# A two-layer hybrid backbone on 8 cores: another order for the first loads, and modulation taken in pieces

### Which function is being tuned?

```python
def trunk_layer(x, mod, states, p, pos):
    sh1, sc1, g1, sh2, sc2, g2 = jnp.split(mod[:, None, :].astype(x.dtype), 6, axis=-1)
    h = rmsnorm(x, p['norm1_g']) * (1.0 + sc1) + sh1
    mix, new_states = mixer(h, states, p, pos)       # retention, SSD and RG-LRU head groups, output projection
    x = x + g1 * mix
    h = rmsnorm(x, p['norm2_g']) * (1.0 + sc2) + sh2
    x = x + g2 * conv_ffn(h, p)
    return x, new_states

for l in range(DEPTH):                                # DEPTH = 2
    ...
    mod_ctx = (jax.nn.silu(c_ctx) @ w_ada[l] + b_ada[l])[None, :]
    mod_lat = jax.nn.silu(c) @ w_ada[l] + b_ada[l]
    xp, (sr, ss, sl) = trunk_layer(xp, mod_ctx, zero_states, p, None)
    xs, _ = trunk_layer(xs, mod_lat, (state_ret[:, l], ...), p, (rows, cols))
y_prompt, y_sample = rmsnorm(xp, final_norm_g), rmsnorm(xs, final_norm_g)
```

### Which lines change?

SyncE issues the first half of x ahead of all else, then cT, pk, ctab and the second half. The small tables (flags, s0lru, pkf, cmat, rope, the first states) wait until the fourth w_ada piece has landed, and the second group's x until ScalarE's first SiLU of the g projection. GpSimd issues the four w_ada pieces and the v and k weights at once, with no wait, ahead of its first memset. Shift and scale are made in parts, each with its own semaphore, the pieces' products go to banks 7, 7, 6 and 5, hT tiles wait for their half of the scale only, and the first v projection waits tile by tile.

```diff
         def sp_program(e):
             q = Lane(e)
-            for kc in range(8):
-                e.dma_start(out=cTf[:, kc, :], in_=cT_d[kc * 128:(kc + 1) * 128, :]).then_inc(*tick("ld_cT", kc, by=16))
-            for l in range(L):
-                e.dma_start(out=pk[:, l, :], in_=pk_d[l]).then_inc(*tick("ld_pk", l, by=16))
             for tb in range(2):
                 for kc in range(8):
                     e.dma_start(out=xT[:, kc, tb * 512:(tb + 1) * 512], in_=xT_d[kc * 128:(kc + 1) * 128, tb * 512:(tb + 1) * 512]).then_inc(*tick(f"ld_x0{tb}", kc, by=16))
                 if tb == 0:
+                    for kc in range(8):
+                        e.dma_start(out=cTf[:, kc, :], in_=cT_d[kc * 128:(kc + 1) * 128, :]).then_inc(*tick("ld_cT", kc, by=16))
+                    for l in range(L):
+                        e.dma_start(out=pk[:, l, :], in_=pk_d[l]).then_inc(*tick("ld_pk", l, by=16))
                     e.dma_start(out=ctab[:], in_=ctab_d).then_inc(*tick("ld_tab", 0, by=16))
+            q.wait_ge(*at(f"w{slot_of[3]}", 3))
             e.dma_start(out=flags[:], in_=flags_d).then_inc(*tick("ld_c", "flags", by=16))
...
                 if (l, g) == (0, 0):
+                    q.wait_ge(*at("act_rg", l, g, 0))
                     for kc in range(8):
                         e.dma_start(out=xT[:, kc, 1024:1536], ...)
...
-                    q.wait_ge(*at("dve_ada", 0, 0))
+                    q.wait_ge(*at("dve_ada", 0, 3))
...
-                    if pi == 0 and c % 4 == 0:
-                        q.wait_ge(*at("act_h", l, 0, 1, c // 4, 7))
+                    if pi == 0 and c == 4:
+                        q.wait_ge(*at("act_h", l, 0, 1, 1, 7))
...
                     for kc in range(8):
+                        if i == 0:
+                            q.wait_ge(*at("act_h", l, 0, 1, 0, kc))
...
-                        pe_ada(q, e, 0, piece, 7)
+                        pe_ada(q, e, 0, piece, (7, 7, 6, 5)[piece])
...
-            q.wait_ge(*at("dve_mod", 0, 8))
             for tb in range(2):
                 for kc in range(8):
+                    q.wait_ge(*at("dve_scale", kc // 4))
...
                     if (tb, kc) == (0, 4) and k == (0, 0, 1):
                         dve_tables_end(q, e, 0)
-                        dve_mod(q, e, 0, 0, 4, 7)
+                        dve_shift(q, e, 0, 2, 7)
+                        dve_shift(q, e, 2, 3, 6)
+                        dve_scale(q, e, 0)
+                    if (tb, kc) == (1, 0) and k == (0, 0, 1):
+                        dve_shift(q, e, 3, 4, 5)
+                        dve_scale(q, e, 1)
...
+        def dve_shift(q, e, p0, p1, bank):
+            c = slice(p0 * 4, p1 * 4)
+            q.wait_ge(*at("pe_ada", "piece", place[0, 0, ("ada", p1 - 1)]))
+            e.tensor_tensor(out=modT[:, 0, c, :], in0=ps[bank][...], in1=bc(pk[...]), op=ALU.add).then_inc(*tick("dve_ada", 0, p0))
+
+        def dve_scale(q, e, half):
+            k4 = slice(half * 4, half * 4 + 4)
+            q.wait_ge(*at("dve_ada", 0, 2 + half))
+            e.tensor_scalar(out=A1[:, 0, k4], in0=modT[...], scalar1=1.0, scalar2=None, op0=ALU.add)...
+            e.tensor_tensor(out=A1[:, 0, k4], in0=A1[:, 0, k4], in1=bc(pk[...]), op=ALU.mult).then_inc(*tick("dve_scale", half))
...
         def pool_program(e):
...
+            load_next(q, e, 4)
+            load_free(q, e, -1)
             e.memset(ap=bufs[0].ret.KTp[:].bitcast(F32), constant=0.0)
-            q.wait_ge(*at("ld_tab", 0))
-            load_next(q, e, 1)
-            q.wait_ge(*at("ld_x01", 7))
-            load_next(q, e, 3)
-            q.wait_ge(*at("w3", 0))
-            load_free(q, e, -1)
```

More of the change, by code:

```diff
@@ L1651, in dve_norm @@
                     e.tensor_tensor(out=bufs3[2][:, kc % 4, :], in0=xT[:, kc, t0:t0 + 512], in1=bufs3[1][:, tb, :], op=ALU.mult).then_inc(*tick("dve_tmpx", *k, tb, kc))
+        def dve_shift(q, e, p0, p1, bank):
+            c = slice(p0 * 4, p1 * 4)
+            q.wait_ge(*at("pe_ada", "piece", place[0, 0, ("ada", p1 - 1)]))
+            e.tensor_tensor(out=modT[:, 0, c, :], in0=ps[bank][:, p0 * 8:p1 * 8].rearrange("p (a b) -> p a b", b=2), in1=bc(pk[:, 0, PK_BADA + p0 * 4:PK_BADA + p1 * 4].unsqueeze(2), [128, (p1 - p0) * 4, 2]), op=ALU.add).then_inc(*tick("dve_ada", 0, p0))
+        def dve_scale(q, e, half):
+            k4 = slice(half * 4, half * 4 + 4)
+            q.wait_ge(*at("dve_ada", 0, 2 + half))
+            e.tensor_scalar(out=A1[:, 0, k4], in0=modT[:, 0, 8 + half * 4:12 + half * 4, :], scalar1=1.0, scalar2=None, op0=ALU.add).then_inc(*tick("dve_ada", 0, "s", half))
+            q.wait_ge(*at("dve_ada", 0, "s", half))
+            e.tensor_tensor(out=A1[:, 0, k4], in0=A1[:, 0, k4], in1=bc(pk[:, 0, PK_N1 + half * 4:PK_N1 + half * 4 + 4].unsqueeze(2), [128, 4, 2]), op=ALU.mult).then_inc(*tick("dve_scale", half))
         def dve_mod(q, e, l, p0, p1, bank):
```

### Where does the old version spend its time?

How to read it: one execution, slowest core, us unless ns; L and a number is a source line. 1 busy time by engine, 2 the same in 40 slices (tenths; PEclk the granted TensorE clock), 3 DMA queues, 4 the chain that set the end, 5 groups by cost and what they waited for, 6 DMA issues and landing times.

```text
span 1827.0 us, 29960 instructions; the slowest of 8 cores (1784.2 to 1827.0 us)
## 1 busy us (share of the span) xinstructions
PE 1438.1 (79%) x10338; PEld 946.9 (52%) x10338; DVE 1242.0 (68%) x1896; ACT 930.6 (51%) x1582; POOL 358.1 (20%) x398
## 2 busy tenths in 40 slices
PE   2577755679998987689897685557999898769997
PEld 0244543438885553348644453333888554435853
DVE  2576677748996356739868657874999625764954
ACT  4374753455554455335647476345555446534551
POOL 2431017500001102310033100850000020331000
PEclk8788976789999989889999898788999998889977
DMA  9830254782223522099642125426231352209773
GB/s 197 162 68 14 50 94 103 139 138 48 55 48 68 96 46 45 20 155 170 115 86 59 23 50 91 109 53 130 47 71 33 69 105 50 43 9 161 139 127 138
DMA packets 48228, 156.52 MB, mean 86 GB/s; under 512 B 13648, under 2 KB 21712, under 8 KB 38352
## 3 DMA queue, kind: packets, MB, share of 16 engines
q0 software_dynamic: 25344, 130.65, 40.9%
q1 hardware_dynamic: 22736, 23.96, 4.1%
HBM read 271.83 MB, written 13.39 MB: 156 GB/s over the span
## 4 chain that ended last, share of the span: by engine, by line
PE 38%; DVE 29%; issue 17%; ACT 8%; DMA 5%; POOL 2%; DVEq 1%; SPq 1%; ACTq 0%; POOLq 0%
PE psd L638 10%; DVE uacc L2141 8%; PE psd L1185 7%; PE psd L1159 5%; DVE actT L2131 4%; DMA wbuf<-wpk 4%; PE psd L834 2%; PE psd L1028 2%; DVE Sst L1980 2%; DVE cacc L1856 2%; PE psd L791 2%; ACT Sbf L1357 1%; DVE Sst L1983 1%; DVE As L1997 1%; DVEq L107 1%
## 5 line engine op out<-in xcount | busy, mean ns | idle before, releaser
L1185 PE MATMUL psd<-h2T,wbuf 128*128 128x258 bf16 x4224 | 487.4, 277 | 28.6 <-DVE h2T L1816 21.0
L1185 PEld LDWEIGHTS psd<-h2T,wbuf 128*128 128x128 bf16 x4224 | 413.1, 99 | 103.4 <-issue 38.5
L513 POOL DMA_DIRECT2D wbuf<-wpk x156 | 84.2, 543 | 1178.5 <-PE psd L1185 497.5
L638 PE MATMUL psd<-actT,wbuf 128*128 128x512 bf16 x1056 | 250.9, 399 | 21.8 <-DVE uacc L2143 18.3
L1631 ACT ACTIVATE uacc<-psd,pk 128x512 f32<-128x512 f32 x264 | 195.6, 768 | 60.7 <-PE psd L1185 60.1
L2141 DVE SCALAR_TENSOR_TENSOR uacc<-psd,pk,uacc 128x512 f32<-128x512 f32 x264 | 196.1, 743 | 33.7 <-ACT uacc L1631 33.7
L2143 DVE SCALAR_TENSOR_TENSOR uacc<-psd,pk,uacc 128x512 f32<-128x512 f32 x264 | 198.0, 750 | 28.5 <-DVE uacc L2141 1.4
L2066 DVE SCALAR_TENSOR_TENSOR xT<-psd,modT,xT 128x512 f32<-128x512 f32 x96 | 71.8, 747 | 197.8 <-PE psd L638 124.0
L638 PEld LDWEIGHTS psd<-actT,wbuf 128*128 128x128 bf16 x1056 | 106.9, 102 | 156.5 <-issue 62.1
L1619 ACT ACTIVATE uacc<-uacc 128x512 f32<-128x512 f32 x132 | 83.2, 630 | 184.2 <-DVE uacc L2143 184.1
L1028 PE MATMUL psd<-X,cmat 128*128 128x384 f32 x192 | 93.5, 641 | 26.2 <-POOL X L2200 26.2
(11 more groups left out here) (249 smaller groups left out, 2181.3 us busy)
## 6 DMA issues: line engine op xcount, KB each, us to landing
wbuf<-wpk POOLq DMA_DIRECT2D x76, 1024.0 KB, 11.4
wbuf<-wpk POOLq DMA_DIRECT2D x32, 704.0 KB, 7.9
wbuf<-wpk POOLq DMA_DIRECT2D x24, 768.0 KB, 7.7
xT<-xT SPq DMA_DIRECT2D x24, 256.0 KB, 8.9
yT<-yo SPq DMA_DIRECT2D x24, 256.0 KB, 2.1
o_ssd<-Sst SPq DMA_DIRECT2D x24, 192.0 KB, 2.2
wbuf<-wpk POOLq DMA_DIRECT2D x8, 512.0 KB, 7.0
wbuf<-wpk POOLq DMA_DIRECT2D x16, 256.0 KB, 7.5
```

The costliest lines, as they stand in the source:

```text
L513: e.dma_start(out=wbuf[s][:, 0:nk * ncols], in_=wpk_d[pl][:, off:off + nk * ncols]).then_inc(*tick(f"w{s}", i, by=16))
L638: ins = e.matmul(out=ps[bank][:, :], lhsT=wv[:, kc, :], rhs=bufs[g].actT[:, kc, tb * 512:(tb + 1) * 512], start=(kc == 0), stop=(kc == 21))
L1185: ins = e.matmul(out=pair(pd[u % 4])[:, s2, 0:258], lhsT=wv[:, kc, j * 128:(j + 1) * 128], rhs=B.h2T[:, kc, 2 * p + s2, :], start=(kc == 0 ...
```

### How fast was the old version?

| | before |
|---|---|
| measured time, median of 3 | 1813.49 us (1812.18 to 1962.95) |
| span of the profiled execution, slowest core | 1827.0 us |
| spans of the other cores | 1784.2 to 1813.5 us |
| busy: TensorE / VectorE / ScalarE / GpSimd | 79% / 68% / 51% / 20% |
| DMA bytes: software queue, hardware queue | 130.65 MB, 23.96 MB |
| w_ada piece as written to its slot | 1024 KB |
| v, k, q piece as written | 768 KB |
| one x copy (eight a half) | 256 KB |
| ctab / one pk copy / one rope copy | 642 KB / 176 KB / 256 KB |

### What was predicted before the run?

DMA bounds setup: x lands at 58 us, then 11.2, 1.8 and 11.4 us end hT at about 82.5 instead of 71.6, 11 us late and never regained. Forecast 1825 us, range 1802 to 1835.

### Faster or slower?

The kernel now needs 1.1% more time.

| | before | after |
|---|---|---|
| measured time, median of 6 | 1814.81 us | 1834.87 us |
| ratio after to before, 95% interval | | 1.0111 (1.009 to 1.0131): 16 to 24 us slower |
| span of the profiled execution | 1827.0 us | 1831.9 us |
| spans of the other cores | 1784.2 to 1813.5 us | 1818.6 to 1829.5 us |
| last hT tile begins, mean of the 8 cores | 70.5 us | 85.0 us |

The profiled core of before (core 1) was 13.5 us longer than any other, and so the two profiled spans stand closer than the times. Set against each other core by core, the traces show the last hT tile 12.9 to 17.8 us late on every core. Some executions of every kernel had a low granted clock on part of the cores and took longer; the ratios leave these out.

What follows compares the result with a forecast made beforehand.

Steps and rivals of the forecast that it cites:

- about 29 GB/s: Setup loads: rate left to x beside weights, 179 GB/s of traffic less 150 for weights, against 311 alone.
- Landing of x at 58 us: Setup: x's later half lands when everything issued is through, at 58 us against 31.28 before.
- the sum: Setup DMA: start 3.5 us, four pieces 28, v and k 10.5, x/pk/ctab 16.8, cT 3, less 3.6: 58 us.
- 3.6 us' worth: Setup DMA: time subtracted for loads of the other queue that pass beside the weights, 3.6 us.
- The 3 us for the 8-byte rows of the conditioning: Setup DMA: time allowed for cT's tiny packets, 3 us.
- 11.2 + 1.8 = 13 us: Setup after x lands: ScalarE's squares, roots and tables 11.2 us, then mask and modulation 1.8 more.
- hT itself, 11.4 us: Setup on ScalarE: making hT takes 11.4 us, ending at about 82.5 us instead of 71.6.
- making shift and scale in pieces saves nothing: Setup modulation: pieces and waits per tile save nothing once x lands late.
- Nothing later gives it back: After setup: the 11 us by which hT ends late is not regained later.
- an even split of the queues: Setup DMA, strongest opposing case: x lands by 36 to 40 us, hT ends at 59 to 63, kernel 1803 us.

### Why was the prediction right, and where it was short?

**The main cause.** The change makes the kernel 1.11% slower (1.009 to 1.0131, 16 to 24 us), because GpSimd asks for six weight pieces at once, beside the first copies of x. The weights come on one DMA queue, x and the conditioning on another, and the engines alternate between the two packet by packet: from 12 to 24 us 240 weight packets with 1.71 MB passed beside 245 packets of x with 0.44 MB. A weight row is 8 KB, a row of x 2 KB, a row of the conditioning 8 bytes. So the second half of x, which ScalarE and TensorE need before anything else can go on, lands at 59.13 us instead of 31.28. With the weights at once as the only edit on the kernel before, the last hT tile came 12.9 us late, the mean of the cores' spans rose by 12.3 us, and the ratio was 1.0073 (1.0031 to 1.0115). With the weights' old waits put back into the changed kernel, the time was that of before (ratio 0.999, 0.995 to 1.0031). With the weights cut into packets an eighth as large, all else as changed, x landed at 44.32 us and the loss was gone as well (0.9991, 0.9955 to 1.0027).

Point by point:

- **Direction and mechanism: right.** The prediction said that x beside weights moves at about 29 GB/s, against 311 alone, in turns by packet. The packet counts show it: 0.44 MB in 12 us is 37 GB/s. The 29 was too low, because in the stretch that it was read from, 49 to 56 us of the kernel before, a third of the rows beside the weights were the 768 bytes of the first states; from 51 to 58 us of the same trace x has 0.26 MB in 7 us, 37 GB/s too.
- **Landing of x at 58 us: right, but two errors in the sum cancel, and that is luck.** Measured were 59.13. That x's second half comes through last, behind everything issued, held. The sum had a start of 3.5 us, four w_ada pieces at 7 us, v and k at 10.5 together, so that the weights would be through at 42 us; then 16.2 us for what was left of the other loads. The first weight packet started at 6.8 us and the last one of v and k ended at 47.9, so the weights were 6 us later than that. But the other queue had moved 2.10 MB by 46 us, ahead of the weights and beside them, where the sum let 3.6 us' worth pass, some 1.1 MB at 311 GB/s; after 47.9 us only 11.2 us were left to 59.13. The 3 us for the 8-byte rows of the conditioning rested on no row.
- **From that landing to the first hT tile, 11.2 + 1.8 = 13 us: right.** It took 72.38 - 59.13 = 13.25 us. The 11.2 run from 31.28 us to the end of this row of the kernel before:

```profile
42.29 0.21 ACT L1307 ACTIVATE rend<-rend 128x24 f32<-128x24 f32 x1
```

- **hT itself, 11.4 us: too short.** It took 13.16, with a pause of 1.62 us in it, in which ScalarE waits for the scale of the second half of the features. VectorE now makes that scale after four more tiles of normalized x (tmpx), although the weight piece had long been there. The prediction said that making shift and scale in pieces saves nothing; they cost that pause. The end of hT was forecast for 82.5 us and came at 85.54; the mean of the cores is 14.5 us late instead of 11.
- **"Nothing later gives it back": right; the size of the loss was forecast too small.** The first SiLU of g is 14.8 us late and the end of the first up-projections 13.5, so nothing is regained. The step of the prediction that fell short is the equation of total loss and setup loss, at 11 us: setup alone lost 14.5, and the whole 16 to 24. The forecast of 1825 us was 10 us below the measured 1834.87, which lies only 0.13 us inside its range of 1802 to 1835. Whether more than setup's loss is lost is not settled: 16 to 24 us against 14.5 says so, but with the weights at once as the only edit the cores lost 12.3 us on the mean and setup 12.9, so nothing further.
- **What the deferrals would have brought.** The prediction priced an even split of the queues, with the fourth weight piece at 46 us. No run had such a split. But with the weights waiting as before and 3 MB of x and tables deferred, that piece came only 1.1 us earlier on the mean of the cores: that traffic had had only about a tenth of the engines' time, and from 38 to 54 us the weights moved 2.39 MB without it and 2.40 MB beside it. Instead, VectorE waited 8.62 us for the deferred flags, where it had waited 2.13 us for hT, and its first operation with them ended 4.4 us later than before.

**What stays open** are the last few us of the total. Timed once more beside the kernel before, the changed kernel had a ratio of 1.0214 (1.0146 to 1.0282), but with a lower granted clock, 0.8895 against 0.8992 of the kernel before, so it does not tell. In the traces the shift grows from 13.5 us near 580 us to 22.6 at the end of the last up-projections, and from 900 to 1300 us the granted clock of the changed kernel was 0.85 or 0.86 on every core, that of the kernel before 0.87 to 0.89. Busy time by stretch on core 7, before and then after (stretch, busy of TensorE, its weight loads, VectorE, ScalarE and GpSimd, then clock, DMA share, GB/s):

```profile
900.00:1300.00 400.00, 291.02 (x2088) 178.16 (x2087) 284.45 (x451) 225.12 (x402) 110.45 (x101) 0.89 0.38 74
```

```profile
900.00:1300.00 400.00, 285.82 (x1978) 172.32 (x1977) 277.66 (x443) 219.98 (x394) 110.29 (x104) 0.85 0.43 78
```

The low clock there needs no late start. Two kernels whose time was that of before have the low clock there as well, 0.85 to 0.87 with the weights waiting again and 0.84 to 0.87 with small weight packets, and in their traces the cores fall back in the same way: from 4.2 us near 580 us to 9.3 at the end of the second layer's first up-projections (near 1430 us), and from -1.0 to 11.0. All these shifts are against one trace of the kernel before, whose cores had more clock in that stretch and took 1805.0 us on the mean, against 1808.7 over 18 later runs. So the growth from 13.5 to 22.6 us is no measure of a further loss. Loading the second group's x later is not shown to cost anything either: with both deferrals undone setup still lost 13.4 us and the mean of the cores 15.7, with an interval of 0.1 to 1.4% on the ratio.

### What carries over to other kernels?

When two DMA queues are both full, count packets, not bytes: the queue with the small rows gets one row for each large one of the other. So a load that the first step needs must be through, or nearly, before the bulk load with wide rows is let in behind it; a wait ahead of the bulk load that looks idle may be what protects it. If they have to run together, cut the wide rows, which brought x from 59 to 44 us here, at the price that the four w_ada pieces were in at 52.7 us instead of 38.3.

Taking small-row traffic out of the way of a wide-row load freed hardly anything here, 1.1 us for 3 MB deferred, and can put the moved loads behind the next wide ones, where they arrive late.

### What did the runs show of the hardware that was not expected?

- A copy of 1 KB in rows of 8 bytes takes as many turns, 128, as one of 256 KB in rows of 2 KB. Eight of them stood 38.4 us (median) from issue to landing, partly behind x, and from 36 to 44 us 235 hardware packets with 0.06 MB went by beside 239 of weights.
- The issuing engine is held up with the queue. SyncE took 24.36 us to issue eight copies of cT, and 13.65 us for two of pk, where before it took 3.68 and 0.90.
- Weights in rows of 1 KB or less were not slower by themselves: 1.51 MB from 46 to 56 us, with nothing of the other queue beside them, against 2.39 MB in 16 us in full rows. What small rows change is the share: from 12 to 24 us the weights moved 1.39 MB instead of 1.71, x and the other loads 0.63 MB instead of 0.44.
